# Attention's interleaved projection filler, issued in two pieces per unit instead of one

**Trace summary.** How to read it: one execution, slowest core, us unless ns; L and a number is a source line. 1 busy time by engine, 2 the same in 40 slices (tenths; PEclk the granted TensorE clock), 3 DMA queues, 4 the chain that set the end, 5 groups by cost and what they waited for, 6 DMA issues and landing times. The chain is left out here.

```text
span 1802.3 us, 20271 instructions
## 1 busy us (share of the span) xinstructions
PE 1619.7 (90%) x7889; PEld 1312.4 (73%) x7889; DVE 1025.1 (57%) x1003; ACT 879.2 (49%) x1028; POOL 394.1 (22%) x266
## 2 busy tenths in 40 slices
PE   6999989999989999697999897399999999999990
PEld 5788767777878788465788686388887877777770
DVE  5100154444454465475632533788888888888872
ACT  5311154444444322364421322278777777777762
POOL 2222143232221432155332000101111111111110
PEclk8999989999999999798999898599999999999995
DMA  5222111112122110562331433589999999999965
GB/s 154 82 94 74 45 25 41 42 36 65 54 53 66 53 52 24 152 188 84 120 122 64 163 106 145 213 322 382 376 373 370 366 354 370 354 356 361 354 229 207
DMA packets 165659, 319.46 MB, mean 177 GB/s; under 512 B 28080, under 2 KB 105008, under 8 KB 156352
## 3 DMA queue, kind: packets, MB, share of 16 engines
q1 hardware_dynamic: 154624, 295.13, 46.7%
q0 software_dynamic: 9216, 16.81, 3.7%
q10 hardware_dynamic: 1728, 6.29, 1.0%
HBM read 292.90 MB, written 42.04 MB: 186 GB/s over the span
## 5 line engine op out<-in xcount | busy, mean ns | idle before, releaser
L2406 DVE TENSOR_TENSOR weights_lo<-weights_raw,weights_hi 128x2048 fp32r<-128x2048 f32 x192 | 437.3, 2291 | 87.2 <-ACT weights_hi L2347 87.0
L2347 ACT ACTIVATE weights_hi<-weights_raw 128x2048 fp32r<-128x2048 f32 x192 | 366.1, 1918 | 115.9 <-DMA weights_raw<-in_w 67.7
L250 PE MATMUL ps<-h_hi,w_hi 128*128 128x512 f32 x768 | 310.1, 404 | 4.8 <-ACT gate_stage L1027 3.2
L250 PE MATMUL ps<-h_lo,w_hi 128*128 128x512 f32 x768 | 304.5, 396 | 0.0
L250 PE MATMUL ps<-h_hi,w_lo 128*128 128x512 f32 x768 | 304.3, 396 | 0.0
L445 POOL TENSOR_TENSOR w_lo<-w_raw,w_hi 128x1024 fp32r<-128x1024 f32 x48 | 118.1, 2460 | 390.5 <-ACT w_hi L441 389.9
L250 PEld LDWEIGHTS ps<-h_hi,w_hi 128*128 128x128 f32 x768 | 145.3, 189 | 37.7 <-issue 5.7
L2324 POOL DMA_INDIRECT sum_rows<-y_out,gather_src x32 | 61.9, 1933 | 497.8 <-ACT y_out L2360 497.8
L250 PEld LDWEIGHTS ps<-h_hi,w_lo 128*128 128x128 f32 x768 | 144.7, 188 | 35.3
L250 PEld LDWEIGHTS ps<-h_lo,w_hi 128*128 128x128 f32 x768 | 145.1, 189 | 31.3
L2477 PE MATMUL ps<-weights_hi,x_hi 128*128 128x512 f32 x512 | 161.4, 396 | 0.0
(11 more groups left out here) (321 smaller groups left out, 2660.1 us busy)
## 6 DMA issues: line engine op xcount, KB each, us to landing
weights_raw<-in_w SPq DMA_DIRECT2D x256, 512.0 KB, 6.7
weights_raw<-in_w SPq DMA_DIRECT2D x64, 1024.0 KB, 12.9
w_raw<-in_w_in SPq DMA_DIRECT2D x48, 512.0 KB, 4.0
row_sums<-a_rows SPq DMA_DIRECT2D x8, 1024.0 KB, 6.8
gate<-gate_rows SPq DMA_DIRECT2D x16, 512.0 KB, 4.3
gate_rows<-gate_stage SPq DMA_DIRECT2D x28, 256.0 KB, 4.6
x_all<-in_x SPq DMA_DIRECT2D x8, 512.0 KB, 7.2
silu_z<-stage ACTq DMA_DIRECT2D x8, 512.0 KB, 2.6
```

Source lines behind the costliest of these rows:

```text
L250: ins = pe.matmul(out[n], a, b[n], start=opens, stop=closes)
L2347: act.activation(weights.hi[:, s, :, :], weights.raw[:, r, :, :], ACT.Copy).then_inc(w_hi_done[s], 1)
L2406: dve.tensor_tensor(weights.lo[:, s, :, :], weights.raw[:, r, :, :], weights.hi[:, s, :, :].bitcast(F32), ALU.subtract).then_inc(w_lo_done ...
```

**Timings so far.**

- time, median of 3 runs: 1808.87 us (1807.65 to 1810.59)
- the profiled execution: 1804.09 us, span 1802.3 us
- TensorE busy over the span: 1619.7 us (90%)
- VectorE, ScalarE busy: 1025.1 us (57%), 879.2 us (49%)
- granted TensorE clock, mean: 0.955
- attention: about 243 to 598 us of the span

**Task.**

```python
def one_block(args):                     # 128 queries of every head
    qb, Fq, i = args
    s = jnp.einsum("bhqd,bhkd->bhqk", qb, kh, preferred_element_type=jnp.float32) * scale
    s = s + Fq[..., None] - F[:, :, None, :]
    q_pos = i * Q_BLOCK + jnp.arange(Q_BLOCK)
    s = jnp.where(key_pos[None, :] <= q_pos[:, None], s, -jnp.inf)
    p = jax.nn.softmax(s, axis=-1)
    return jnp.einsum("bhqk,bhkd->bhqd", p.astype(vh.dtype), vh)
```

**Patch.** Each unit's four filler steps are issued as two and two. The first two stay ahead of the unit's transposes, behind the scores of the coming group. The last two come after the transposes (and after the second score tile, in a group's first unit) and ahead of the products with v of the unit before. Steps, operands, banks and the order on all other engines stay the same.

```diff
-            def fill(i, m):
+            def fill(i, m, part):
 
-                fill_with(fill_steps(units, i, m))
+                steps = fill_steps(units, i, m)
+                fill_with(steps[:2] if part == 0 else steps[2:])
...
                     if more:
                         score(*after(i, g)[0])
                     for k, m in enumerate(range(upto[g], upto[g + 1])):
-                        fill(i, m)
+                        fill(i, m, 0)
                         if m == 0:
                             pe.wait_ge(v_ready, i + 1)
                         turn(i, m)
                         if k == 0 and more:
                             score(*after(i, g)[1])
+                        fill(i, m, 1)
                         if m > 0:
                             weigh(i, m - 1)
```

**Outcome.** The edit cost 1.6% of the run time.

The changed kernel takes 1836.82 us (median of 4 runs, 1834.24 to 1838.65), the kernel before 1808.26 us beside it (1807.24 to 1810.59). The ratio is 1.0155, 95% interval 1.0137 to 1.0173: slower by 28.6 us, and inside the predicted range (1818 to 1844).

What follows compares the result with a forecast made beforehand. The prediction took TensorE to bound attention and summed 9 + 14 + 4 + 2 - 3 = +26 us, taken as +23 us since some waits absorb one another. It forecast 1832 us, with a range of 1818 to 1844.

Steps and rivals of the forecast that it cites:

- TensorE bounds attention; no work is removed, so at most 20 us can be gained.: Attention: TensorE is busy 335.2 of 355 us, so the change can gain at most the 20 us of idle time.
- The next half block waits about 0.4 us for the emptied bank, 23 times: +9 us.: Start of a half block: only products with v cover bank 7's emptying, so TensorE waits about 0.4 us, 23 times: +9 us.
- Units 5 and 15, whose normalisation queues behind the emptying: 1.8 us, 8 times, +14 us.: After units 5 and 15: parts and next normalisation queue behind the emptying, two steps as cover; 1.8 us, 8 times: +14 us.
- Change of pair: +4 us for v's split, +2 us for the last unit's parts.: Three changes of pair: first transposes wait for v's split, +4 us; last unit's parts come later behind the emptying, +2 us.
- Some 3 us come back where ScalarE was busy and emptied late.: Attention, where ScalarE was busy and emptied the bank late: some 3 us are gained back.
- Some of these waits will absorb one another, so +23 us.: Sum over attention: +26 us of terms, taken as +23 us because some waits absorb one another; all reaches the end.
- two steps between transposes and products give the other engines time: 1800 us: Attention: half the idle time goes, queues hide odd units' waits, 1800 us; chance of faster by over 0.2%: 0.06.

**Why the prediction was right, and where its sum was off.**

**Main cause.** The kernel got 28.6 us slower (1836.8 against 1808.3 us) because less of TensorE's other work now lies between the end of a half block of filler and the things that depend on that end. (Each pair of heads is worked in 20 units. Filler is the projection work, four steps to a unit, that TensorE does between attention's own matmuls. A half block is eight such steps into the one PSUM bank that they share; it ends in every second unit.) At that end ScalarE empties the bank, and only then makes the high part of the same unit, on which VectorE's low part and the next normalisation wait. This chain has a fixed length. From the start of the emptying to the transposes of unit 16 it takes 4.63 us before and 4.59 us after, and to the next pair's first transposes 7.93 and 7.92 us. Two filler steps (1.4 us) and a unit's transposes, which lay inside these times as TensorE's cover, now lie ahead of them. So each such stretch is 1.7 us longer: 4 times at unit 16 (6.7 us), 3 times at a change of pair (5.1 us). The emptying and reuse of the single bank, a shorter chain, had transposes and products beside it and now has only the products: 0.4 to 0.6 us in four or five places of a pair, 7.8 us in all. These three make 19.6 of the 28.0 us by which attention ends later.

Four runs bear this out. With only the order on ScalarE swapped, so that a unit's high part no longer queues behind the emptying, the kernel took 1821.4 us (ratio 1.0074 instead of 1.0155) and unit 16's wait was gone. With all ends of half blocks moved two steps ahead, so that four steps lie between them and the next unit's transposes again, the stretches to unit 16 and to the next pair were as long as before the change (the kernel still took 1832.3 us, by longer waits for the bank). With the filler split only in the units where no half block ends, unit 16's transposes still had two steps instead of four ahead of them and waited 2.1 us, against 0.8 us before the change; the waits for the bank stayed at 2.6 us. With it split only where a half block ends, the 24 waits for the bank came back, 8.8 us, and unit 16 waited 0.9 us. That kernel took 1831.8 us (1.0129), but 8.4 us of its loss lie at units 1 and 2 (2.2 us in the changed kernel), where TensorE now waited 2.6 us for probabilities; so its time doesn't tell the share of the bank. The splitting itself costs nothing that shows: the stretches to units 3, 7, 9, 11 and 15, split like the others, changed by less than 0.1 us each.

**"TensorE bounds attention; no work is removed, so at most 20 us can be gained."** Right. The work at full clock is about 333 us of starts in either trace; what grew, by an estimate from the distances between starts, is the time stood still, from 26.5 to 46.6 us, and the half clock's share, from 2.3 to 9.1 us.

**"The next half block waits about 0.4 us for the emptied bank, 23 times: +9 us."** Right in mechanism and nearly in size: 24 waits instead of 6, of 0.3 to 0.5 us, and the stretches in question grew by 7.8 us.

**"Units 5 and 15, whose normalisation queues behind the emptying: 1.8 us, 8 times, +14 us."** Right at unit 15 (4 times 1.7 us at unit 16's transposes), mis-sized at unit 5. I took the 1.95 us of the normalisation at unit 15 for both. At unit 5 the same shape takes 0.75 us, as no GpSimd subtraction runs beside it and no weights are prepared ahead of the high part; the stretches to units 5 and 6 grew by 3.5 us together, and only about 0.3 us a pair of that is a wait for the normalisation. The rest is made of other short waits behind the same queue: with the high part ahead of the emptying on ScalarE the two stretches grew by 0.8 us only. With all 3.5 us counted the term was 10.2 us, not 14.

**"Change of pair: +4 us for v's split, +2 us for the last unit's parts."** Near: 3 times 1.7 is 5.1 us, against 6.

**"Some 3 us come back where ScalarE was busy and emptied late."** Mostly wrong: 0.3 us in three of the pairs at unit 12, about 1 us.

**"Some of these waits will absorb one another, so +23 us."** As measured, the terms are 7.8 us (0.9 us that came back already taken off), 10.2 and 5.1 us, together 23.1 us. That this is the +23 us of the forecast is luck: the terms were some 5 us too big, and 5 us too much was taken off for what would come back and be absorbed. Something was absorbed (the 1.3 us wait of unit 1's transposes vanished in two of the three later pairs). The 5 us by which the forecast of 1832 us fell short lie where it had no term: 3.2 us in two stretches at a lower granted clock, 1.7 us in small ones. That clock fell to 1.2 GHz in four stretches of 3.4 us inside attention after TensorE had stood still at a change of pair or at unit 16, and at attention's start it stayed there until 245.9 instead of 241.9 us. Measured at the transposes, that cost 1.6 us at the start and 1.6 us once later. The part at the start need not be the change's, as two executions with the same code there had the clock back at 241.4 and at 246.9 us. The other three stretches cost nothing that shows: with dummy transposes in the long waits the clock stayed at 2.4 GHz in all but one stretch, and the kernel took 1839.2 us (1.0164) instead of 1836.8 us. The Trainium skill, "TensorE: Matmul & The Clock Gate", section Terms, puts the penalty of throttled time at its length times one minus the granted share, so here at half its length; by that the four stretches would be 6.8 us of loss. The trace doesn't agree, and the measurement decides: about 1.6 us, since TensorE waited less for chains of the other engines after three of them.

**The rival, "two steps between transposes and products give the other engines time: 1800 us".** It needed the odd units' waits to be hidden. The kernel with only the even units split, in which no half block ends, comes closest to that and was still 13 us slower than the one before the change (1.0078): unit 16's transposes waited 2.1 us, as two steps ahead of them are too few for a chain that is 4.6 us long.

**What stays open.** Moving all half blocks' ends by two steps, ahead of the transposes, did not help (1832.3 us): waits for probabilities and low parts fell from 18.5 to 3.1 us, but those for the emptied bank rose from 8.7 to 20.9 us. A second filler bank might separate the two; this kernel uses all eight, and it wasn't tried. In the even-split kernel the clock's own cost lies between nothing and some 5 us (1.0078 without dummies, 1.0053 with them, overlapping intervals).

**What to carry to other kernels.**

When filler work is moved between the steps of a pipeline, look first at its last instruction: list what starts there (a bank to be emptied, a queue that handles the emptying first), measure each chain from that point to the next thing TensorE needs, and compare it with the TensorE work that is left beside it. A single buffer with filler on both sides of every step has only half of the other work to hide its emptying. And an engine with an in-order queue should take first what is ready first: with the high part ahead of the emptying on ScalarE, half of this loss came back.

**What the runs showed of the hardware.**

A normalisation of 128 by 1024 numbers on VectorE took 0.75 us alone and 1.90 to 1.96 us where a GpSimd subtraction of 2.4 us was under way: one began at 414.91 us, 1.0 us into the subtraction, and ended 0.55 us after it, as if held until then. In seven of the eight kernels all 28 normalisations of this shape ahead of unit 16 overlap a subtraction and end 0.54 to 0.56 us after it (1.90 to 1.96 us); in the eighth, with the high part ahead of the emptying, none overlaps and all four take 0.75 us. The Trainium skill, "SBUF — State Buffer", section "SBUF: two separate sides", says that a VectorE instruction in a two-port mode and a GpSimd instruction take a shared pair of ports for a whole instruction, whichever starts first, and the other one blocks; by that rule, this case's trace agrees, with 1.91 against 0.75 us.

A lower granted clock is not lost time in itself. Stretches of 3.4 us at half clock came and went between kernels of the same work (four inside attention after the change, none before, one with dummy transposes), and the time followed them only where TensorE had no later wait to take them up.
